# A decoder layer on one core: the attention stage takes the query tiles in rising order in place of falling order

## The edit

`tile_at` gives the query tile that stands at a position of the order. It returned tile 15 for position 0 and tile 0 for position 15; now position and tile are the same. The same list builder runs on it, so that each tile's body now carries the preparation of the next larger tile, where before it carried that of the next smaller one. The jobs of a tile stay the same; what is tied to positions (the zero writes at position 2, the convolution steps by number of the score job) stays at its position.

```diff
 def tile_at(k):
 
-    return NT - 1 - k
+    return k
```

## The computation

```python
def nsa(q, kc, vc, ks, vs, kw, vw, gates, slopes):
    # per block of 128 queries: scores on compressed keys, softmax, output o_c
    pc = masked_softmax(sc, (c_end[None, :] <= t[:, None]))
    oc = jnp.einsum('bgrqn,bngd->bqgrd', pc.astype(vc.dtype), vc)
    # block choice from the same probabilities
    imp = jnp.einsum('bgrqn,nj->bgqj', pc, overlap)
    score = jnp.where(valid, imp + jnp.where(forced, BIG, 0.0), -BIG)
    top, idx = lax.top_k(score, n_sel)
    ...
    # selected blocks: kpos <= tt and the block is chosen -> o_s
    # window: (d >= 0) & (d < WINDOW) & (kpos >= 0)        -> o_w
    o = gates[..., 0:1] * o_c + gates[..., 1:2] * o_s + gates[..., 2:3] * o_w
    return o.reshape(b, s, N_HEADS * HEAD_DIM)

def reference(x, p, ...):
    h = rmsnorm(x, attn_norm_g[i]); z = h @ w_in[i]
    ...
    attn = nsa(q, kc, vc, k_sel, kv[:, :, 3], k_win, kv[:, :, 5], nsa_gates, slopes)
    y_a = attn @ w_attn_out[i]
    y_c = conformer_conv(...)
    x = x + (mg[..., :D_MODEL] * y_a + mg[..., D_MODEL:] * y_c) @ w_out[i]
    x = x + hier_moe(...)
    x = x + gate * (p[i] @ w_ple_proj[i])
```

## Where the time went without the edit

| | before |
|---|---|
| median of 3 runs | 3972.6 us (3968.4 to 3972.71) |
| the profiled execution | 3971.13 us |
| its span | 3969.5 us |
| PE busy | 3774.4 us (95%) |
| DVE busy | 1659.2 us (42%) |
| ACT busy | 919.9 us (23%) |
| POOL busy | 424.5 us (11%) |

### Its profile

The page is one execution under the profiler, slowest core; times in us unless marked ns, Lnnn a source line. Parts: engine busy times, 40 slices in busy tenths (PEclk is TensorE's granted clock), DMA queues, the critical chain, the costliest instruction groups (busy, mean ns, idle before and its releaser), DMA issues. The chain is left out here.

```text
span 3969.5 us, 46124 instructions
## 1 busy us (share of the span) xinstructions
PE 3774.4 (95%) x16490; PEld 2285.7 (58%) x16491; DVE 1659.2 (42%) x4205; ACT 919.9 (23%) x1784; POOL 424.5 (11%) x594
## 2 busy tenths in 40 slices
PE   8999988999999996999999999699999999997999
PEld 4555555555555553444444444378888787876444
DVE  1111125566565564887787787500000001001444
ACT  1111123444444552011011111011111111111332
POOL 1111133111112110000000000000000000000121
PEclk9999997999999998999999999799999999998999
DMA  4111116000000004111111111468465377575332
GB/s 156 48 48 48 43 42 227 6 12 6 12 6 11 12 12 158 52 35 46 54 35 46 54 37 44 153 231 321 157 243 214 133 271 264 203 272 193 112 115 98
DMA packets 184553, 419.78 MB, mean 106 GB/s; under 512 B 12789, under 2 KB 49145, under 8 KB 184472
## 3 DMA queue, kind: packets, MB, share of 16 engines
q1 hardware_dynamic: 153592, 310.08, 22.2%
q10 hardware_dynamic: 18080, 62.40, 4.1%
q0 software_dynamic: 12800, 46.27, 3.4%
HBM read 330.71 MB, written 88.01 MB: 105 GB/s over the span
## 5 line engine op out<-in xcount | busy, mean ns | idle before, releaser
L1475 DVE SCALAR_TENSOR_TENSOR conv_acc<-conv_in,conv_tapsT,conv_acc 128x128 f32<-128x128 f32 x1920 | 511.9, 343 | 0.0
L464 PE MATMUL a_Z<-w_proj,a_hT 128*128 128x512 f32 (+1 forms) x1280 | 506.0, 556 | 0.7 <-ACT a_hT L341 0.7
L1380 PE MATMUL d_G<-w_merge,d_hT 128*128 128x512 f32 x1024 | 446.9, 594 | 0.0
L464 PEld LDWEIGHTS a_Z<-w_proj,a_hT 128*128 128x128 f32 x1280 | 242.7, 191 | 253.3 <-issue 238.4
L1807 PEld LDWEIGHTS e_GT<-e_xT,w_gate 128*128 128x128 f32 x3008 | 346.1, 193 | 23.3 <-issue 23.3
L1807 PE MATMUL e_GT<-e_xT,w_gate 128*128 128x128 f32 x3008 | 346.5, 276 | 0.9 <-DVE e_xT L1851 0.9
L1812 PE MATMUL e_UT<-e_xT,w_up 128*128 128x128 f32 x3008 | 343.6, 275 | 0.0
L1812 PEld LDWEIGHTS e_UT<-e_xT,w_up 128*128 128x128 f32 x3008 | 339.7, 192 | 0.0
L1822 PE MATMUL e_Y<-w_down,e_hT 128*128 128x512 f32 x752 | 335.3, 599 | 0.0
L1380 PEld LDWEIGHTS d_G<-w_merge,d_hT 128*128 128x128 f32 x1024 | 193.2, 191 | 231.4 <-issue 231.4
L1855 DVE TENSOR_TENSOR e_hT<-e_UT,e_siluT 128x512 f32<-128x512 f32 x47 | 32.5, 692 | 646.5 <-PE e_UT L1812 646.5
(11 more groups left out here) (347 smaller groups left out, 4384.9 us busy)
## 6 DMA issues: line engine op xcount, KB each, us to landing
w_gate<-in_w_exp_gate SPq DMA_DIRECT2D x32, 2048.0 KB, 10.7
w_up<-in_w_exp_up SPq DMA_DIRECT2D x32, 2048.0 KB, 15.6
w_down<-in_w_exp_down SPq DMA_DIRECT2D x32, 2048.0 KB, 20.7
y_d<-e_y_rows ACTq DMA_DIRECT2D x47, 512.0 KB, 8.4
y_d<-zero_row SPq DMA_DIRECT2D x4, 4096.0 KB, 29.1
w_proj<-in_w_in SPq DMA_DIRECT2D x4, 2048.0 KB, 15.6
a_x_rows<-in_x SPq DMA_DIRECT2D x16, 512.0 KB, 4.2
hT_d<-a_hT SPq DMA_DIRECT2D x16, 512.0 KB, 2.6
```

What stands on the lines that cost most here:

```text
L464: last = nc.tensor.matmul(Z[n][:, 0:m], hT[:, k, :], w[:, k, o:o + m], start=(k == 0), stop=(k == KD - 1))
L1380: last = nc.tensor.matmul(G[b][:, :], hT[:, k, :], K.wm[half][:, k, ts(b, HALF)], start=(k == 0), stop=(k == KD - 1))
L1475: ins = nc.vector.scalar_tensor_tensor(acc[:, k, :], src, cwT[:, k, t:t + 1], acc[:, k, :], ALU.mult, ALU.add)
```

## A guess before measuring

The prediction took TensorE to bound attention, with only idle time and low-clock work able to change. Its terms, -6 + 4 + 2 = 0, gave 3972 us, range 3958 to 3988.

## On the chip

Change in run time: +0.64%.

The changed kernel takes 3997.3 us (median of 3 runs, 3995.49 to 3998.4) against 3972.6 us before: ratio 1.0064, 95% interval [1.0047, 1.0081]. It is slower by 24.7 us, outside the predicted range.

The account below looks back on a forecast made before the run.

Parts of the forecast that it names:

- The end: Last tiles of attention: with dense tile 15 last, only a closing chain of about 5 us is left; -6 us.
- The first tile's window maxima: Start of attention, at half clock: they shrink from 20 jobs to 2, but the same work is done by 640 us; 0.
- The small bodies: Bodies of 4, 8 and 12 score jobs must cover the next larger tile's preparation; 4 us more idle time.
- 4 jobs less cover: In each small body, the score jobs lost for covering the next tile's preparation, a chain of about 20 us alone; 4 us.
- the 2 us for the convolution steps: Convolution steps move from large tiles to tiles 2 to 11, where VectorE is already busy 32 us in 50; +2 us.
- The rival named for a slower end: Sparse small tiles keep TensorE at half clock some 20 us longer, query load waits; 3986 us; slower by over 0.2%: 0.28.
- The other half of that rival: At the start of attention, the fourth query tile's load waits behind the zero writes; part of the 3986 us case.

## Looking back

### Why the prediction was wrong: tile 0's body had nothing to hide a preparation behind

The forecast was 3972 us, no change, as the sum of -6 us at the end, 0 at the start and +6 us in the small tiles. The kernel takes 3997.3 us, 24.7 us more.

**What holds the outcome.** In every order, each tile but the first has its preparation (transposed queries, compressed scores, softmax, block choice, maxima) run inside the body of the tile ahead of it, and one body, the last, carries none. Before, that free body was tile 0's, with 4 score jobs, too short to hide anything. After the change it is tile 15's, with 42, which could hide the longest chain and hides nothing, while tile 0's 4 jobs must hide tile 1's. Two runs show that this is the main cause, each by moving a single tile. Rising order with tile 0 put last took 3979.4 us, which brings back 18 of the 24.7 us. The old falling order with only tile 15 put last took 3987.6 us, 14.9 us over the kernel before it, though nothing else was moved to the start. In that run tile 0 takes 27.0 us from the end of the tile ahead to its own, in place of 7.1 us. These 20 us are about the length of the chain alone: 602 to 624 us for the first tile before, at half clock. Two more orders show the same tile: with 15 down to 4 first and then 0 to 3, its body must carry tile 1's preparation and it takes 36.0 us, and with 3 down to 0 first it carries tile 4's and takes 35.2 us.

The loss has two forms, waiting and a lower clock, and both single moves show both. With only tile 15 put last, TensorE (PE) idles 8.0 us more and does 14.6 us more of its work at half clock, which at half of that is 7.3 us. With tile 0 put last, the time at half clock is back at 42.2 us, beside 43.9 us before and 65.9 us after the change.

The accounts close, from the last output copies of the tiles in the traces. With only tile 15 moved, tile 14 ends 81.2 us earlier (723.75 for 804.93 us), tiles 13 to 2 take the same 707.5 us, tile 1 takes 5.2 us and tile 0 19.9 us more, and tile 15 alone takes 73.5 us: 17.4 us, and the spans of the two profiled executions differ by 17.8 us. From the changed kernel to the one with tile 0 last, tile 1 ends 34.1 us earlier (679.69 for 713.83 us), tiles 2 to 14 take 0.8 us less, tile 15 takes 11.7 us more since it carries tile 0's preparation, and tile 0 adds 7.0 us: -16.2 us, where the spans differ by -16.8 us. Tile 0's preparation thus costs 12 us in the largest body. A large body that carries none saves less than a small body that must carry one loses.

**The end: right in its size.** The prediction took 6 us off because tile 15 stays dense at the end. Idle time of PE from 1450 us to the end of the stage fell from about 14.5 to 7 us. But the prediction said that the bodies of the last two tiles before cover nothing. Only tile 0's did; tile 1's body carried tile 0's preparation, and the two took 25.5 and 7.1 us.

**The first tile's window maxima: not shown to be nothing.** They were counted as 0, since the body behind them starts at the same half clock. They took 11 us before and 4 us after (10 jobs before, not the 20 of the prediction, and 2 after), and the clock rose 5 us earlier, at 635 us for 640 us before, and fell again at 642 us. No run parts this step from the rest.

**The small bodies: the step that failed.** The prediction took the loss as a matter of "4 jobs less cover" for each pair and put 4 us on it, and 2 us on the convolution. It missed that the pairs don't cancel: tile 0's body used to carry no preparation at all and now carries a whole one of about 20 us against some 7 us of its own. That term was mis-sized by more than 15 us: tile 0's body took 19.9 us more when it had to carry tile 15's preparation and 28.9 us more when it had to carry tile 1's, where the whole term for the small bodies was 4 us. The rising order among tiles 0 to 3 is not what costs by itself: with these four first but in falling order the kernel took 3997.3 us, the same as the change, and tile 0's body again carried a preparation. The 2 us for the convolution steps, which stand in tiles 2 to 12, are not refuted: with them moved to the large tiles the kernel took 3992.7 us, some 5 us less, but its attention stage was only 0.9 us shorter in the trace and its waits the same.

**The rival named for a slower end came in part: the half clock did come back.** The prediction named some 20 us more at half clock, for an end at 3986 us. It showed for 22 us more of the stage (65.9 for 43.9 us), not as a longer first stretch but anew, from 642, 679.5 and 720.5 us on, at waits of 2.7, 2.1 and twice 1.2 us for the normalization. PE did 20.3 us more of its work in it, which by half is 10 us of the stage's 22.5 us. It follows from the same waits in the small bodies, and it isn't the main part of the loss: with the jobs of tiles 0 to 3 reordered so that the normalization comes early, it went (42.4 us), idle time grew by 4.0 us, and the stage took 960.6 us, 4.9 us less than the changed kernel's and still 17.6 us over before. The whole time shows next to none of this gain: the median was 3995.7 us beside 3970.9 us for the kernel before, and in the profiled execution the stages behind attention took 3.9 us more. With the waits filled by matmuls of no use, the half clock went as well (45.4 us) and the stage was 1.8 us shorter, though 13.6 us of work were added; the time was 3993.9 us, 22.9 us over before.

The Trainium skill, in TensorE: Matmul & The Clock Gate, section "HAM oscillation — how this bites in real kernels", tells of a clock that falls when PE idles between groups of work, and prices it as the time at the low clock times the missing share of the clock. The first agrees with this trace, by the clock's fall at the waits above. By the second, an estimate, the 23.5 us of half clock that the reordered kernel took away would be 12 us; its stage got 4.9 us shorter, since idle time and work at full clock came up against it, so that in a stretch held in part by a chain across engines the measured gain was less than half of that price.

The other half of that rival, the query load held up behind the zero writes, is ruled out: PE waited for a query tile only once in the stage, 4.2 us at its start, and with the zero writes moved to the ninth tile in the order the kernel took 3997.1 us.

**What stays open.** With tile 0 last the stage is still 6.4 us over before, and no run says from what. How the loss parts into waiting and clock is known only by the account and two traces: about 10 us by the account for the clock, 4.9 us by what a new order won back. The order with 15 to 4 first and then 0 to 3 lost 11.4 us, less than the change; its trace shows tile 0 taking 28.9 us more and tile 3, whose small body is left free there, 15.5 us less.

### What to carry to other kernels

In a pipeline where each block's work hides the next block's preparation, don't compare only neighbouring pairs: ask which block is left with nothing to hide and which has to hide most with least. Of the orders tried here those with the shortest block at the end, where nothing needs cover, were the fastest (3972.6 and 3979.4 us). When a lower clock shows in a stretch full of waits, take the waits away by order before pricing it: part of what the clock gives back may turn into idle time (here 4 of 11 us). And when a gain of a few microseconds is sought in a kernel of 4 ms, read the length of the stage from the trace beside the whole time: another stage can hide it, as it did here.

### What the runs showed of the hardware

TensorE's granted clock fell from 2.4 to 1.2 GHz at quite short waits. In the order with 15 to 4 first it fell at 1426.2 us, near the end of a wait of 2.94 us, behind 785 us at full clock, and stayed down for 20 us. In the changed kernel it fell at 642.0 us, near the end of a wait of 2.72 us, and stayed down for 17 us; it fell at 679.5 us behind a wait of 2.11 us, and at 720.5 us behind two waits of about 1.2 us each, which end at 717.4 and 719.2 us, and came back 6.8 us later each time. With the waits for the normalization filled or moved, PE kept full clock from its first rise to the last microseconds of the stage but for three pieces of 3.4 us each.
